# A hybrid convolution and gating layer on eight cores: first tile by weight rows, sums behind za, four conv result buffers

**Trace summary.** The page is one execution under the profiler, slowest core; times in us unless marked ns, Lnnn a source line. Parts: engine busy times, 40 slices in busy tenths (PEclk is TensorE's granted clock), DMA queues, the critical chain, the costliest instruction groups (busy, mean ns, idle before and its releaser), DMA issues.

```text
span 1559.2 us, 21059 instructions; the slowest of 8 cores (1543.7 to 1559.2 us)
## 1 busy us (share of the span) xinstructions
PE 1383.0 (89%) x6630; PEld 652.4 (42%) x6630; DVE 769.8 (49%) x1300; ACT 573.4 (37%) x900; POOL 340.9 (22%) x307
## 2 busy tenths in 40 slices
PE   4786978999899969979989997997997998999796
PEld 1343534555556524434433443443443443344342
DVE  5334517523555535366257355454545625635645
ACT  0253424426677544234225214314423422512430
POOL 0110104105666122032032022002203203202201
PEclk9798988999999989989999998998998999999898
DMA  9998998575553534553472464355455356246332
GB/s 291 255 194 192 195 208 154 132 175 142 133 143 103 172 142 140 212 189 135 162 270 81 162 241 154 125 212 188 147 203 189 136 182 250 87 157 253 152 135 109
DMA packets 111260, 268.99 MB, mean 173 GB/s; under 512 B 5808, under 2 KB 73776, under 8 KB 93744
## 3 DMA queue, kind: packets, MB, share of 16 engines
q1 hardware_dynamic: 94512, 250.87, 47.2%
q0 software_dynamic: 16640, 16.78, 9.1%
HBM read 248.75 MB, written 50.33 MB: 192 GB/s over the span
## 4 chain that ended last, share of the span: by engine, by line
PE 58%; DMA 11%; DVE 11%; issue 6%; POOL 6%; ACT 5%; SPq 1%; DVEq 0%; POOLq 0%; ACTq 0%
PE ps L291 32%; PE ps L298 7%; PE ps L444 6%; PE ps L327 5%; DMA sb_gw_f<-w_in 4%; PE ps L397 4%; POOL sb_S L999 4%; DMA sb_gt_f<-b_gate_bc 2%; DVE sb_S L791 2%; DMA scr_y<-sb_yR 2%; ACT sb_sq L555 2%; PE ps L407 2%; DMA scr_a<-sb_aTs 2%; DVE sb_xf L809 1%; DVE sb_small L609 1%
## 5 line engine op out<-in xcount | busy, mean ns | idle before, releaser
L291 PE MATMUL ps<-sb_hT,sb_wb 128*128 128x512 bf16 x2560 | 601.4, 390 | 65.4 <-ACT sb_sg L566 61.6
L291 PEld LDWEIGHTS ps<-sb_hT,sb_wb 128*128 128x128 bf16 x2560 | 255.7, 100 | 390.3 <-issue 106.9
L909 POOL TENSOR_TENSOR sb_small<-sb_small 128x1 f32<-128x1 f32 x96 | 75.6, 787 | 878.6 <-DVE sb_small L618 770.2
L291 PE MATMUL ps<-sb_hT,sb_gluw 128*128 128x512 bf16 x1024 | 235.1, 389 | 14.7 <-DVE sb_gateb L673 11.5
L291 PEld LDWEIGHTS ps<-sb_hT,sb_gluw 128*128 128x128 bf16 x1024 | 102.3, 100 | 137.5 <-issue 28.4
L781 DVE TENSOR_TENSOR sb_s<-sb_s,sb_sg 128x512 bf16<-128x512 bf16 x128 | 56.8, 465 | 179.7 <-ACT sb_sg L566 135.8
L1004 POOL TENSOR_TENSOR sb_t32a<-sb_ys,sb_meanB 128x512 f32<-128x512 bf16 x64 | 79.7, 1256 | 219.4 <-DVE sb_rstdB L863 192.1
L444 PE MATMUL ps<-sb_s,sb_wb 128*128 128x512 bf16 x512 | 120.9, 379 | 0.0
L397 PE MATMUL ps<-sb_wb,sb_hT 128*128 128x512 bf16 x512 | 120.9, 379 | 0.0
L298 PE MATMUL ps<-sb_ys,sb_wb 128*128 128x512 bf16 x512 | 120.9, 379 | 0.0
L892 DVE TENSOR_TENSOR sb_mbt<-ps,sb_sg 128x512 bf16<-128x512 f32 x64 | 44.2, 691 | 142.9 <-PE ps L298 142.9
(11 more groups left out here) (96 smaller groups left out, 1371.5 us busy)
## 6 DMA issues: line engine op xcount, KB each, us to landing
sb_wb<-scr_w SPq DMA_DIRECT2D x128, 1024.0 KB, 6.6
sb_xn<-x SPq DMA_DIRECT2D x32, 512.0 KB, 18.6
sb_xf<-x SPq DMA_DIRECT2D x32, 512.0 KB, 7.9
out<-sb_xf SPq DMA_DIRECT2D x32, 512.0 KB, 3.3
scr_w<-w_in POOLq DMA_DIRECT2D x10, 1024.0 KB, 28.6
sb_ada<-w_ada SPq DMA_DIRECT2D x8, 1024.0 KB, 21.0
sb_gw_f<-w_in SPq DMA_DIRECT2D x4, 2048.0 KB, 41.6
scr_a<-sb_aTs SPq DMA_DIRECT2D x16, 512.0 KB, 18.1
```

The costliest lines, as they stand in the source:

```text
L291: last = pe.matmul(b[:, :], w[:, kc, (n % 4) * 128:(n % 4) * 128 + 128], h_strip(i, kc), start=(kc == 0), stop=(kc == 7))
L909: pool.tensor_tensor(out=rstd1[k][:, :], in0=tmp1[k][:, :], in1=neghalf[:, 0:1], op=ALU.pow).then_inc(sem["pool_rstd"], 1)
```

**Starting point.**

| | us |
|---|---|
| median of 3 runs (lowest to highest) | 1562.87 (1562.46 to 1563.16) |
| the profiled execution, its own time | 1560.71 |
| span of its slowest core, which the profile shows | 1559.2 |
| spans of the eight cores | 1543.7 to 1559.2 |
| PE busy | 1383.0 (89% of the span) |
| DVE, ACT, POOL busy | 769.8, 573.4, 340.9 |

**Computes.**

```python
mod = c @ w_ada + b_ada
shift, scale, gate = split(mod, 3)
h = rmsnorm(x, g_pre) * (1 + scale) + shift
p = h @ w_in            # val | gate | za | u | v | zb | ga | gb, 1024 columns each
a = val * sigmoid(gate)
y = silu(layernorm(causal_depthwise_conv31(a) + conv_b)) * silu(za)
v = layernorm(gelu(v))              # then, per head, a causal 128 x 128 mixing in chunks of 128 rows
s = tril(w_s) @ v + b_s
yB = (gelu(u) * s * silu(zb)) @ w_sgu_out
yA = y @ w_conv_out
x = x + gate * ((sigmoid(ga) * yA + sigmoid(gb) * yB) @ w_o)
return rmsnorm(x, g_final)
```

**Patch.**

- *First tile.* w_in's gate and val columns come as 16 transfers of 128 weight rows (`gate_f`, `val_f`); POOL alone casts them (`cast_rows`). In tile 0 PE works row by row into eight banks (`first_tile`); eight buffers take the sigmoid. x of tiles 1 and 2 is loaded earlier, v's weights in tiles 5 and 6, taps in tile 1 (built in tile 2), the gate bias at the start, where it goes into the first sum. The late casts are spread: six in tiles 1 to 4, one behind each of the eight groups. The modulation sums are taken in the other order, and ACT loads a table at the start.
- *Convolution.* Four `yR` buffers; ACT issues the stores itself. Mixing jobs come one to two steps later.
- *Late tiles.* `ys` (y) and `ms` (merged product) trade places in memory, so y's first load waits for conv, not for mixing; the first pieces take other buffers (`SLOT`). The statistic stands behind za0 (za2 in tile 0). Squares are spread over zb3 to zb6 (zb6 to u4 in tile 0), POOL's `rstd` stand between its additions. In the last tile rows 0 and 1 are scaled by ACT and POOL.

The diff, cut to its core:

```diff
+SLOT = [(0, 2, 3, 1)[n % 4] for n in range(len(STREAM))]
...
-    if g == 0:
-        return []
-    return ([2 * t - 2, 2 * t - 1] if 1 <= t <= 4 else []) if g == 7 else ((), (0,), (1,), (2,), (3,), (4,), (5,), (6, 7))[t]
+    o = []
+    if g > 1 and t < 2:
+        o.append((g - 2, 6 + t))
+    if 0 < g < 7 and t > 1:
+        o.append((g - 1, t - 2))
+    if g == 7:
+        o += [(6, h) for h in ((), (0,), (1, 2), (3, 4), (5, 6, 7), (), (), ())[t]]
+    return o
+
+
+def stat_place(i):
+
+    return 3 if i == 0 else 1
+
+
+def squares_at(i, place):
+
+    if i == 0:
+        return {6: (0, 1), 7: (2,), 8: (3,), 9: (4,), 10: (5,), 11: (6,), 12: (7,)}.get(place, ())
+    return {3: (0, 1, 2, 3, 4), 4: (5,), 5: (6,), 6: (7,)}.get(place, ())
 
 
...
+        n = stat_place(i)
+        o += [("u", i, j) for j in range(8)] + [("za", i, j) for j in range(n)]
+        o += [("stat", i, 0), ("stat", i, 1)] + [("za", i, j) for j in range(n, 8)]
...
-        gw_f = [at("gw_f%d" % k, off, [128, 8, T], F32)
-                for k, off in enumerate((112 * KB, 128 * KB, 144 * KB, 168 * KB))]
...
+        gate_f = [at("gate_f%d" % k, (112 + 4 * k) * KB, [128, 2, T], F32) for k in range(8)]
+        val_f = [at("val_f%d" % k, (144 + 4 * k + (8 if k > 3 else 0)) * KB, [128, 2, T], F32) for k in range(8)]
...
-        yR = [at("yR%d" % k, Z + 34.5 * KB + 2 * KB * k, [128, 4, NB], BF16) for k in range(2)]
+        yR = [at("yR%d" % k, Z + off * KB, [128, 4, NB], BF16) for k, off in enumerate((34.5, 36.5, 44.5, 46.5))]
...
-        ys = at("ys", Z, [128, 8, T], BF16)
-        ms = at("ms", Z + 8 * KB, [128, 8, T], BF16)
+        ys = at("ys", Z + 8 * KB, [128, 8, T], BF16)
+        ms = at("ms", Z, [128, 8, T], BF16)
...
+            def first_tile(kind, cast0):
+
+                jobs = [None] * 8
+                for kc in range(8):
+                    on.wait_ge("pool_cast", cast0 + kc + 1)
+                    on.wait_ge(*h_ready(0, kc))
+                    for j in range(8):
+                        if kc == 0:
+                            jobs[j] = take(kind, 0, j)
+                        w = gluw[(0 if kind == "gate" else 1) + 2 * (j // 4)]
+                        last = pe.matmul(jobs[j][:, :], w[:, kc, (j % 4) * 128:(j % 4) * 128 + 128], h_strip(0, kc),
+                                         start=(kc == 0), stop=(kc == 7))
+                        if kc == 7:
+                            last.then_inc(sem["pe_" + kind], 1)
+
+            first_tile("gate", 0)
+            first_tile("val", 8)
+            for kc in range(8):
+                transposes(1, kc)
...
-                for j in range(8):
+                for j in range(stat_place(i), 8):
...
+            act.activation(out=small[0:1, 4:5], in_=ident32[0:1, 0:1], func=AF.Copy)
...
-                    if m >= 2:
-                        on.wait_ge("st_y%d" % (m % 2), 16 * (m // 2))
+                    if m >= 4:
+                        on.wait_ge("st_y%d" % (m % 4), 16 * (m // 4))
...
+                    if t % 2 == 1:
+                        on.wait_ge("act_conv", 4 * m + 4)
+                        dst = scr_y.rearrange("(g c) p n -> (c p) g n", c=8)[:, 4 * m:4 * m + 4, :]
+                        act.dma_start(out=dst, in_=yR[m % 4].ap()).then_inc(sem["st_y%d" % (m % 4)], 16)
...
+            def squares(i, place):
+                for j in squares_at(i, place):
+                    on.wait_ge("ld_y", 16 * (i + 1))
+                    if j > 2:
+                        on.wait_ge("pool_s2", 7 * i + j - 2)
+                    if i > 0:
                         on.wait_ge("dve_lnmul", 8 * i)
...
-                    if j == 3:
-                        squares(i)
+                    squares(i, j)
...
-                    if j == 4:
+                    squares(i, 8 + j)
+                    if j == (7 if i == 0 else 5):
                         high_parts(i)
...
+            for u in range(2):
+                on.wait_ge("pool_rstd", 4 * NT + 32 + 4 * (NT - 1) + u + 1)
+                act.activation(out=xf_[u][:, :], in_=xf_[u][:, :], func=AF.Copy,
+                               scale=rstd1[u]).then_inc(sem["act_fin"], 1)
...
-                        dve.tensor_scalar(out=gateb[:, sl], in0=gt_f[0][:, sl], scalar1=col(C_C, 0), scalar2=None,
-                                          op0=ALU.mult).then_inc(sem["dve_gacc"], 1)
+                        on.wait_ge("ld_bgate", 16)
+                        dve.scalar_tensor_tensor(out=gateb[:, sl], in0=gt_f[0][:, sl], scalar=col(C_C, 0),
+                                                 in1=gateb[:, sl], op0=ALU.mult,
...
-                on.wait_ge("ld_bgate", 16)
                 for half in range(2):
                     sl = slice(half * 512, half * 512 + 512)
                     on.wait_ge("pe_mod", 4 + half)
-                    dve.tensor_tensor(out=gateb[:, sl], in0=bank("mod", 0, 3 + half)[:, :], in1=gt_f[0][:, sl],
-                                      op=ALU.add).then_inc(sem["dve_gate"], 1)
+                    dve.tensor_copy(out=gateb[:, sl], in_=bank("mod", 0, 3 + half)[:, :]
...
-                if nxt and i > 0:
-                    xprep_a(i + 1, 0)
-                    xprep_a(i + 1, 1)
+                if nxt:
+                    for u in range(2 if i > 0 else 4):
+                        xprep_a(i + 1, u)
                 for j in range(4):
                     glu_val(i, j)
-                    if nxt and (i == 0 or j < 2):
-                        xprep_a(i + 1, j if i == 0 else j + 2)
+                    if nxt and i > 0 and j < 2:
+                        xprep_a(i + 1, j + 2)
...
-                    if j == 5:
+                    if j == (7 if i == 0 else 6):
...
-            out_rows_of(NT - 1)
+            residual(NT - 1, 0)
+            residual(NT - 1, 1)
+            rank2 = residual(NT - 1, 2)
+            rank3 = residual(NT - 1, 3)
+            finish_rows(NT - 1, 2, rank2)
+            finish_rows(NT - 1, 3, rank3)
...
+            def cast_rows(n):
+                kc = n % 8
+                on.wait_ge("ld_gw%d" % n, 16)
+                src = gate_f[kc] if n < 8 else val_f[kc]
+                pool.tensor_copy(out=glu_all[:, n // 8:4:2, kc, :], in_=src[:, :, :]).then_inc(sem["pool_cast"], 1)
+
+            for n in range(8):
+                cast_rows(n)
+            rstd(0, 5)
+            rstd(1, 5)
+            cast_rows(8)
+            rstd(2, 5)
+            cast_rows(9)
+            rstd(3, 5)
+            for n in range(10, 16):
...
-                if i == 0:
-                    on.wait_ge("pool_cast", 4)
-                    for half in range(2):
-                        pool.dma_start(out=vw[half].ap(), in_=win_piece("v", half)
-                                       ).then_inc(sem["ld_w%d" % half], 16)
-                elif i < 5:
-                    cast()
-                    on.wait_ge("pe_val", 8 * i + 2)
-                    cast()
-                if i == 4:
+                if i == 2:
                     for m in range(4):
                         build_taps(m)
-                if i >= 5:
+                if i in (5, 6):
+                    pool.dma_start(out=vw[i - 5].ap(), in_=win_piece("v", i - 5)
+                                   ).then_inc(sem["ld_w%d" % (i - 5)], 16)
+                for k in range({1: 2, 2: 2, 3: 1, 4: 1}.get(i, 0)):
                     cast()
...
-                if g < 3:
-                    cast()
+                cast()
...
-                if i > 0:
-                    for u in range(4):
-                        rstd(u, 5)
                 for j in range(1, 8):
+                    if i > 0 and j in (3, 5, 7):
+                        rstd((j - 3) // 2, 5)
...
+                if i > 0:
+                    rstd(3, 5)
...
+                if u < 2:
+                    on.wait_ge("act_fin", u + 1)
+                    pool.tensor_tensor(out=xf_[u][:, :], in0=xf_[u][:, :], in1=gfin[:, :],
+                                       op=ALU.mult).then_inc(sem["pool_fin"], 1)
...
+                elif n == 3:
                     on.wait_ge("act_vn", 32)
-                elif n < 4:
+                elif n < 3:
                     on.wait_ge("pe_v", 64)
...
-                on.wait_ge("st_y1", 256)
+                for k in range(4):
+                    on.wait_ge("st_y%d" % k, 128)
                 if i == 0:
-                    on.wait_ge("pe_mix", 64)
+                    on.wait_ge("pe_conv", 64)
...
-            for k, (name, half) in enumerate((("gate", 0), ("val", 0), ("gate", 1), ("val", 1))):
-                if k == 3:
-                    on.wait_ge("act_cast", 4)
-                    for u in range(4):
-                        load_x(1, u)
-                c0 = WIN_COL[name] + half * T
-                sp.dma_start(out=gw_f[k].ap(), in_=win_d.rearrange("(kc q) n -> q kc n", q=128)[:, :, c0:c0 + T]
-                             ).then_inc(sem["ld_gw%d" % k], 16)
-            on.wait_ge("dve_cast", 4)
```

(36 more changed lines are left out.)

143 lines of the change are left out of this document (63 added, 80 removed).

**Estimate beforehand.** PE was taken as the bound, losing 14.75 us per late tile; gains 98 + 36.3 + 6.5 + 5.5 + 2.6 = 148.9 off span 1559.2 give 1410.3, forecast 1414, own range 1398 to 1428, whole range 1393 to 1442.

**Effect.** The edit saved 9.7% of the run time.

The changed kernel took 1411.49 and 1410.77 us; the ratio to the kernel before is 0.9033 (95% interval 0.9011 to 0.9055). The comparison leaves out executions in which one die ran at a lower clock, two of the four here (median of all four 1423.67). Predicted were 1414 and a range of 1393 to 1442.

What follows compares the result with a forecast made beforehand.

Steps and rivals of the forecast that it cites:

- the two row factors: Late tiles, POOL: factors 1 and 3, about 0.5 us each, were to end at T+18.5 and T+29.1.
- the first rival: Late tiles: sums late because DVE's row operations meet POOL's additions four times, or pieces 3 us late; 1442, chance 0.15.
- the foreseen waits: GLU stage: PE's waits of 11.47 us for the gate bias and 4.81 behind the wob products would go.
- the same 21.15 MB come in the same order: GLU, first tile: transfers still set the pace, so val of the first tile ends at 88 (84 to 91).
- I take 100: GLU: the gate bias and mask, ending a list of 25.9 MB, land at 100, between 95 and 104.
- the wait of 4 at the first transposes of tile 2: GLU: PE arrives near 112, transposes start at 116 (111 to 121); a wait of 4 stays, 16.2 us gained.
- gate accumulations of 10 us: GLU, DVE: named among the signs that would show the forecast wrong.
- the 4.7 + 2.6 of its two waits: Convolution: PE waits 4.7 us for banks and 2.6 for mixing, both addressed; gain put at 6.5 (-5 to 9.5).
- delay, but inside the tolerance: Convolution: late-weight casts after every group delay transfers, but four buffers tolerate three pairs of jobs, some 15 us.
- The 10.7 us cast of the last piece: Late tile 0: it starts when y's load does; u's piece, queued behind y, comes 6.5 us late (0 to 10).
- Two DVE operations of 1.28 leave the chain to the end: 2.6: Tail: ACT and POOL scale rows 0 and 1 of the last tile, gaining 2.6 us (0 to 4).
- the exclusion that the same text counts in the late tiles: DVE instructions with two SBUF inputs and GpSimd ones reading SBUF exclude each other: row operation 2.21 us against 1.28 alone.

Runs made afterwards that it cites:

- the last version above: Changed kernel with weight casts re-spread, GpSimd casting without waiting for the modulation, late tile 0 reordered, one-input tail step: 1415.8 to 1422.1 us, ratio 0.9073.

**Why the prediction was right, and where it was not.**

**Late tiles: right.** 14.3 a tile against 14.0, with the times set beside the forecast above within 0.4 us; only the two row factors came later. Of DVE's four row operations one met an addition (849.90, 2.18 us), as in the kernel before, and not all four, as the first rival had it. The reasons held less firmly than the sum: undone alone, the spread squares cost nothing, the statistic's place 0.84, GpSimd's order 5.8, all three 9.1, and a fourth remedy, the square that waits for an older addition, I had not named.

**GLU: the foreseen waits gone, the gain too small.** The step that was mis-sized is "the same 21.15 MB come in the same order, so val of the first tile ends at 85 + 1.1 + 1.7 = 88", and with it the gate bias, of which it says "I take 100", and the wait of 4 at the first transposes of tile 2 that was built on both. PE's timeline on core 3, the answer to the earlier trace rows, and DVE's:

```profile
47.06 31.64 PE L390 MATMUL ps<-sb_hT,sb_glu_all 128*128 128x512 bf16 x128
...
104.18 1.06 PE L305 MATMUL ps<-sb_cst,sb_xn 128*128 128x128 f32 x8
...
203.38 1.94 PE L305 MATMUL ps<-sb_cst,sb_xn 128*128 128x128 f32 x8 [3.50 <-ACT sb_xn L504]
```

```profile
87.88 1.41 DVE L701 SCALAR_TENSOR_TENSOR sb_gateb<-sb_gt_f,sb_cols,sb_gateb 128x512 f32<-128x512 f32 x2 [5.71 <-DMA sb_gateb<-b_gate_row]
```

The first tile's own work ends at 78.7, the gate bias is there at 87.9, and the transposes of tile 2 start at 104.2 without a wait, 28.0 before the 132.20 of the earlier trace rows where I expected 16.2. The pace of 0.25 MB/us was that of a list in which SP waits for four casts of a quarter before it issues the last; no run took that wait out by itself or undid the new order of the first tile, so the cause of this stage's gain is read from the rows and not shown by an experiment. POOL's casts of the val rows in the changed kernel (durations in ns, first and last start):

```profile
L998 POOL CAST sb_glu_all<-sb_val_f x8: 1036/1040/1041, 58.1 to 74.7; 128x1024 bf16<-128x1024 f32 x8
```

The last row is there at 74.7: 21.15 / 74.7 = 0.28 MB/us. Against that stands a wait that I did not see, 3.5 at tile 4's transposes: a store of a took 33 us there, among the casts; with one cast a tile, in the last version above, the wait is under 1 us. One sign that I had named for a wrong forecast, gate accumulations of 10 us, came only in the sum of four, 12.39, none over 3.3, and cost PE nothing on core 3. In later profiles with this stage unaltered GLU was 306.6 to 311.8, and 316.8 on cores 4 to 7 of the run with squares and factors undone, so the gain is 29 to 42, inside 25 to 44.

**Convolution: right on the mean of the first profile, wrong about the slowest core.** 6.4 against 6.5 (0.8 under the 4.7 + 2.6 of its two waits, without a reason given), and the buffers earn it. With the stage unaltered, later profiles read 167.2 to 173.0, a gain of 1.6 to 7.4. That casts behind every group "delay, but inside the tolerance" held for the y stores, of which the slowest landed in 12.4 us on core 3, and failed for another transfer: PE waited for loads of R, 7.3 us on core 3, and these set the slowest core. That it is the casts which make them late is argued from the last version's trace; no run took them out.

**Late tile 0: the waits where they were foreseen, the gain too large.** u0 waited 7.9 (6.5 in the sum), za6 and za7 1.44 and 4.01 (1.1 and 4.3), the first zb piece 1.2 (1.5). PE's rows:

```profile
481.33 7.07 PE L313 MATMUL ps<-sb_hT,sb_wb 128*128 128x512 bf16 x32 [1.23 <-DMA sb_wb<-scr_w]
...
504.95 21.32 PE L313 MATMUL ps<-sb_hT,sb_wb 128*128 128x512 bf16 x88 [7.86 <-DMA sb_wb<-scr_w]
...
533.76 1.89 PE L313 MATMUL ps<-sb_hT,sb_wb 128*128 128x512 bf16 x8 [1.44 <-ACT sb_sg L618]
539.66 5.30 PE L313 MATMUL ps<-sb_hT,sb_wb 128*128 128x512 bf16 x16 [4.01 <-ACT sb_sg L618]
```

All told the loss was 125.4 - 106.3 = 19.1, not 16.3. The 10.7 us cast of the last piece, which I saw, cost more than I gave it: with the last two casts moved the stage fell by 9.1.

**Tail: wrong.** "Two DVE operations of 1.28 leave the chain to the end: 2.6" failed. From the last output product's start to DVE's last product it is 1405.62 - 1384.18 = 21.44, before 1554.86 - 1533.17 = 21.69: 0.25. Of the 2.56, 0.76 and 1.10 went to two small DVE steps that the products which POOL took over held (0.98 and 1.32 in place of 0.22), the exclusion that the same text counts in the late tiles and forgets here.
